# Two-layer hybrid decoder trunk: the first product of quarter 0 with seven half-size products on half of its blocks

## The chip, the cores and the metric

The kernel runs on the 8 cores of one Trainium2 chip. Each core computes one of the 8 sequences of the batch, with its own copy of all weights; the cores do not talk to each other. The metric is the device time in microseconds of the slowest core. Before the change the median of 3 runs is 2606.76 us (2603.13 to 2606.96).

## What is computed

Two layers; each is a mixer and a squared-ReLU MLP (shortened from the reference):

```python
h = rms_norm(x, norm1_g[l])
proj = einsum('bsd,dc->bsc', h, w_in[l])            # 1024 -> 2048
a_out = spatial_gating(...)                         # gMLP, chunks of 128 positions
b_out = conformer_conv(...)                         # GLU, depthwise conv of width 31, LayerNorm, silu
x = x + einsum('bsc,cd->bsd', concat([a_out, b_out]), w_out[l])
h = rms_norm(x, norm2_g[l])
f = square(relu(einsum('bsd,df->bsf', h, w_ff1[l])))   # 1024 -> 4096
x = x + einsum('bsf,fd->bsd', f, w_ff2[l])             # 4096 -> 1024
```

and a last `rms_norm`. x is 4096 positions by 1024 channels for each core.

## The kernel before

**Passes.** A pass `i` is one layer on one block of 1024 positions; there are 8 (0 to 7), and even ones are layer 0. The channels lie on the partitions, the positions are the columns, in two column halves `tt` of 512. X (float32) is the residual, H the normalised input (bf16), F the squared hidden values (bf16), W a ring of 8 weight slots of 1 MB, `ps` the 8 banks of PSUM. All of a pass's work is queued on five engines in an order written out by hand; they wait for each other through semaphores.

**The MLP.** The 4096 hidden channels are worked in four quarters `q` of 1024 (8 blocks `hc` of 128). In quarters 1 to 3 the first product is done in seven half-size products instead of eight (Strassen-Winograd): `p1` to `p7`, each 4 matmuls of 512 columns (`multiply`, L609 to L613), for each pair of blocks `j` and `4 + j`. They need sums of the parts of H (`tile_sum`, L1459: `hsum` 3 and 2 in VN, 4 in GP, 1 in place in H) and sums of the weights (in passes 0 and 1 made by VectorE in `weight_sum` and written to DRAM, afterwards loaded). A PSUM bank is shared along the chain: ScalarE copies a partial result out (`copy_s1`, `copy_s2`, `copy_s5`), TensorE adds the next product to the bank, VectorE adds bank and copy (`c11`, `c12`, `c22`) and ScalarE or VectorE makes relu and square. Quarter 0 does its first product with 8 direct groups of 8 matmuls for each column half (`ff1_mm`, L568 to L579, matmul on L575); ScalarE makes the relu, and VectorE (`ff1_mul`, L1435) or ScalarE the square. `relus_on_vector` says how many of a half's first blocks VectorE takes.

From pass 2 on the second product of quarters 0 to 2 is in seven products too (`x1` to `x7`), with sums of F (`f_sum`, L1515, groups of four operations); in passes 2 and 3 VectorE also makes the sums of its weights, later passes load them. In passes 0 and 1 and in quarter 3 the second product is direct (`ff2_part`, L768).

**Around the place of the change.** The output projection ends the mixer; VectorE adds its banks to X (L1428), ScalarE squares X (L969), TensorE sums the squares over the channels with a matrix of ones (`norm_sum`, L413: four products for the second column half), ScalarE makes the reciprocal root (L978, L980) and VectorE scales to H (`norm_h`, L1268). `ff1` of the first half runs meanwhile. The six PSUM banks of the MLP go round in a queue (`idle`): a group takes the oldest and waits until its last reader is done; a `p1` or `p5` keeps its bank until `p4` or `p3`.

**Weights.** POOL issues the loads in the order of `fills_of`, each into the slot of the fill 8 places before, after that one is used and (passes 0 to 3) written to DRAM by SP. Loads from the float32 weights are in passes 0 and 1 only.

**Taps.** In passes 0 and 1 VectorE also expands the convolution's taps (L1303, L1311; four groups of five operations a pass).

## Time and profile before

| | |
|---|---|
| median of 3 runs | 2606.76 us |
| the profiled execution's own time | 2606.74 us |
| its span, slowest core | 2605.7 us |
| spans of the 8 cores | 2593.3 to 2605.7 us |
| TensorE busy | 2517.5 us (97%), 12201 matmuls recorded |
| VectorE busy | 1749.7 us (67%) |
| ScalarE busy | 1172.0 us (45%) |
| `ps<-H,W` on L575 (the direct first product) | 222.9 us, 1000 recorded |

A few per cent of the matmul records are missing, so counts are a little low (L575 runs 1024 times). PE is TensorE, DVE is VectorE, ACT is ScalarE, SP is SyncE. A matmul of 512 columns is recorded with 379 ns, but the next one starts before it ends.

### The profile page before, as it was taken

To read this page: it belongs to the slowest core of one execution; us is meant where nothing else is said; L and a number is where in the kernel's file an instruction comes from. 1 tells how busy PE (TensorE), PEld (TensorE's weight loads), DVE (VectorE), ACT (ScalarE), POOL (GpSimd) and SP (SyncE) were. 2 spreads that over 40 slices of the span, in tenths; PEclk is the share of its full clock that TensorE was granted. 3 is DMA by queue.
4 is the path that set the end of the run, shared out by engine and by line. 5 is a ranking of instruction groups with operands and counts; after the bars stand their busy time and mean duration, and the time that the engine had idled before them with its cause. 6 is when DMAs were issued, how large, how long until landed. Compare 5 with 4: busy or idle time off the path is not lost.

```text
span 2605.7 us, 39658 instructions; the slowest of 8 cores (2593.3 to 2605.7 us)
## 1 busy us (share of the span) xinstructions
PE 2517.5 (97%) x12201; PEld 1201.1 (46%) x12427; DVE 1749.7 (67%) x2820; ACT 1172.0 (45%) x1973; POOL 150.8 (6%) x256
## 2 busy tenths in 40 slices
PE   7999999999999999999999999999999999999997
PEld 2544445444454444544445444544445444454443
DVE  4655567555767775677766776567766677656876
ACT  3542345423564344543556344363444633455324
POOL 2000000000000000000000000000000000000000
PEclk9999999999999999999999999999999999999999
DMA  9898958998563343433457144243446523433322
GB/s 196 197 207 183 208 113 203 208 210 201 205 218 146 121 179 114 141 133 148 162 183 259 65 178 170 98 148 131 156 139 218 187 107 145 153 107 122 146 106 97
DMA packets 156986, 417.44 MB, mean 160 GB/s; under 512 B 9712, under 2 KB 87664, under 8 KB 124656
## 3 DMA queue, kind: packets, MB, share of 16 engines
q0 software_dynamic: 73504, 231.75, 32.0%
q1 hardware_dynamic: 83280, 183.14, 21.2%
q8 instruction: 109, 1.79, 0.3%
q14 instruction: 93, 0.76, 0.1%
HBM read 350.89 MB, written 110.10 MB: 177 GB/s over the span
## 4 chain that ended last, share of the span: by engine, by line
PE 86%; DVE 6%; issue 3%; DMA 2%; ACT 2%; SPq 0%; DVEq 0%; POOL 0%; ACTq 0%; POOLq 0%
PE ps L611 29%; PE ps L768 15%; PE ps L557 7%; PE ps L575 7%; PE ps L517 4%; PE ps L486 4%; PE ps L428 4%; PE ps L437 4%; PE ps L705 2%; PE ps L496 2%; PE ps L714 2%; PE ps L413 2%; PE ps L695 2%; DVE X L1579 2%; PE ps L684 1%
## 5 line engine op out<-in xcount | busy, mean ns | idle before, releaser
L1579 DVE TENSOR_TENSOR X<-ps,X 128x512 f32<-128x512 f32 x504 | 339.2, 689 | 103.5 <-PE ps L611 66.9
L768 PE MATMUL ps<-F,W 128*128 128x512 bf16 x1756 | 390.4, 379 | 1.9
L611 PE MATMUL ps<-H,W 128*128 128x512 bf16 x1498 | 363.8, 379 | 2.0
L1091 ACT ACTIVATE SQ<-ps 128x512 f32<-128x512 f32 x96 | 57.3, 597 | 584.3 <-PE ps L611 584.3
L768 PEld LDWEIGHTS ps<-F,W 128*128 128x128 bf16 x1792 | 175.3, 98 | 211.4
L1649 DVE TENSOR_TENSOR X<-ps,X 128x512 f32<-128x512 f32 x224 | 151.8, 688 | 135.5 <-PE ps L768 135.1
L557 PE MATMUL ps<-MIX,W 128*128 128x512 bf16 x1024 | 230.3, 383 | 11.2 <-DMA MIX<-gad 8.7
L611 PEld LDWEIGHTS ps<-H,W 128*128 128x128 bf16 x1536 | 150.1, 98 | 181.5 <-issue 1.8
L575 PE MATMUL ps<-H,W 128*128 128x512 bf16 x1000 | 222.9, 379 | 3.6 <-DVE H L1268 2.3
L611 PE MATMUL ps<-VN,W 128*128 128x512 bf16 x759 | 196.1, 379 | 0.5
L1888 POOL DMA_DIRECT2D W<-wbd x162 | 85.5, 531 | 1759.8 <-PE ps L611 767.9
L1268 DVE SCALAR_TENSOR_TENSOR H<-X,PV,NSD 128x512 bf16<-128x512 f32 x208 | 145.4, 749 | 47.5 <-ACT NSD L980 47.5
L611 PE MATMUL ps<-GP,W 128*128 128x512 bf16 x660 | 170.8, 379 | 2.1 <-DVE X L1579 1.8
L557 PEld LDWEIGHTS ps<-MIX,W 128*128 128x128 bf16 x1024 | 100.4, 99 | 134.9 <-issue 20.8
L575 PEld LDWEIGHTS ps<-H,W 128*128 128x128 bf16 x1024 | 99.5, 98 | 125.7 <-issue 9.0
L1428 DVE TENSOR_TENSOR X<-ps,X 128x512 f32<-128x512 f32 x128 | 83.7, 686 | 76.2 <-PE ps L557 75.9
L969 ACT ACTIVATE VN<-X 128x512 bf16<-128x512 f32 (+1 forms) x120 | 73.0, 628 | 136.1 <-DVE X L1428 73.4
L517 PE MATMUL ps<-GP,W 128*128 128x256 bf16 x1024 | 127.9, 273 | 1.6 <-issue 1.0
L611 PEld LDWEIGHTS ps<-VN,W 128*128 128x128 bf16 x768 | 74.3, 98 | 93.1 <-issue 5.3
L486 PE MATMUL ps<-W,H 128*128 128x512 bf16 x488 | 114.0, 379 | 1.3
L1545 DVE TENSOR_TENSOR RT<-ps,RT 128x512 f32<-128x512 f32 x96 | 66.4, 692 | 72.0 <-PE ps L611 72.0
L496 PE MATMUL ps<-H,W 128*128 128x512 bf16 x496 | 112.3, 379 | 0.8
(153 smaller groups left out, 3625.4 us busy)
## 6 DMA issues: line engine op xcount, KB each, us to landing
W<-wbd POOLq DMA_DIRECT2D x162, 1024.0 KB, 7.0
wbd<-W SPq DMA_DIRECT2D x56, 1024.0 KB, 10.6
W<-w_ff POOLq DMA_DIRECT2D x32, 1024.0 KB, 23.1
W<-tapd SPq DMA_DIRECT2D x24, 1024.0 KB, 5.6
X<-xT SPq DMA_DIRECT2D x64, 256.0 KB, 12.1
outT<-X SPq DMA_DIRECT2D x16, 1024.0 KB, 4.3
W<-std POOLq DMA_DIRECT2D x30, 512.0 KB, 5.7
MIX<-xT SPq DMA_DIRECT2D x48, 256.0 KB, 6.1
```

What stands on the lines that cost most here:

```text
L428: pe.matmul(bank(bv), lhsT=W[:, sv, dc, gi * 128:(gi + 1) * 128], rhs=H[:, dc, tsl(tt)], start=(dc == 0), stop=(dc == 7))
L437: mm = pe.matmul(bank(bg), lhsT=W[:, sg, dc, gi * 128:(gi + 1) * 128], rhs=H[:, dc, tsl(tt)], start=(dc == 0), stop=(dc == 7))
L486: mm = pe.matmul(bank(b), lhsT=H[:, dc, tc * 128:(tc + 1) * 128], rhs=W[:, s, dc, :], start=(dc == 0), stop=(dc == 7))
L496: mm = pe.matmul(bank(b), lhsT=W[:, s, dc, cc * 128:(cc + 1) * 128], rhs=H[:, dc, tsl(tt)], start=(dc == 0), stop=(dc == 7))
L517: mm = pe.matmul(o, lhsT=lhs, rhs=GP[:, gi, a, HALO - q:HALO - q + NM], start=(q == 0), stop=(q == NQ - 1))
L557: mm = pe.matmul(bank(b), lhsT=W[:, s, kc, (dco % 4) * 128:(dco % 4 + 1) * 128], rhs=mixv(kc, tt), start=(kc == 0), stop=(kc == 7))
L575: mm = pe.matmul(bank(b), lhsT=W[:, s, dc, (hc % 4) * 128:(hc % 4 + 1) * 128], rhs=H[:, dc, tsl(tt)], start=(dc == 0), stop=(dc == 7))
L611: mm = pe.matmul(bank(b), lhsT=lhs[kc], rhs=rhs[kc], start=start and kc == 0, stop=kc == 3, skip_group_check=True)
L768: mm = pe.matmul(bank(b), lhsT=W[:, s, hc, (dco % 4) * 128:(dco % 4 + 1) * 128], rhs=Fb[:, tt, hc, :], start=first and hc == hcs[0], stop= ...
L1268: dve.scalar_tensor_tensor(out=ho, in0=xa, scalar=pvc(O_G1 if n == "n1" else O_G2, l * 8 + dc), in1=ns, op0=ALU.mult, op1=ALU.mult).then_i ...
L1579: dve.tensor_tensor(out=xs(dco, tt), in0=bank(b), in1=xs(dco, tt), op=ALU.add).then_inc(*done)
L1649: dve.tensor_tensor(out=xs(dco, tt), in0=bank(ff2_bank.get((i, q, tt, dco), 0)), in1=xs(dco, tt), op=ALU.add).then_inc(*C.tick("xf", i, q, ...
```

## The change

In quarter 0 of every pass the hidden blocks 0, 1, 4 and 5 stay direct; blocks 2, 3, 6 and 7 are made by the seven products, `j` = 2 and 3. So `ff1` has 4 groups for each column half, and `p1`/`p2` of j = 2, 3 stand between the halves, the rest behind them. The weight sums for two pairs of blocks are half as wide and fill one slot, `s0`, a new fill of each pass: made by VectorE in passes 0 and 1 (`half_weight_sum`, 128x1024 each) and written to DRAM by SP, loaded by POOL afterwards. The sum of squares of the second column half is queued behind the first `ff1` group instead of the second. VectorE takes 2 of 4 direct blocks (1 in passes 2 and 3). Quarter 0's second product starts in the same order as those of quarters 1 and 2, and `weight_sum` 4 of the second product moves behind `u(3)`. Apart from that, five operations of tap expansion move in pass 0 from the convolution to before the first gate (the others of the convolution go into the gates); the last normalisation of the program has a buffer of its own, and the last 2 MB go out in four stores of 512 KB instead of two of 1 MB. A set of semaphores is shared under another name (`x1` for `xm`).

The diff, cut to its core:

```diff
-HC_ORDER = (0, 4, 1, 5, 2, 6, 3, 7)
-
-
-def first_in_seven(q):
-    return q >= 1
+HC_ORDER = (0, 4, 1, 5)
+
+
+def first_in_seven(q, hc):
...
-    return 1 if LI <= i < 2 * LI else 4
+    return 1 if LI <= i < 2 * LI else 2
...
-            out += [("w1", q, 0), ("w1", q, 1)]
+            out += [("w1", q, 0), ("w1", q, 1), ("s0", q)]
         return out + [("w2", q, 0), ("w2", q, 1)]
-    out += [("w1", q, 0), ("s1", q), ("w1", q, 1)] if q else [("w1", q, 0), ("w1", q, 1)]
+    out += [("w1", q, 0), ("s1", q), ("w1", q, 1)] if q else [("w1", q, 0), ("w1", q, 1), ("s0", q)]
     out.append(("t", q))
...
-        return ("product", ("p2", "p4")[fill[2]], i, q, 3) if first_in_seven(q) else ("ff1", i, q, 1, 4 * fill[2] + 3)
+        return ("product", ("p2", "p4")[fill[2]], i, q, 3) if q or fill[2] else ("ff1", i, q, 1, 1)
+    if kind == "s0":
+        return ("product", "p7", i, q, 3)
...
+            if which == 1 and q == 0:
+                if name in ("s1", "s2", "s3", "s4"):
+                    part = tapflat(slot_of(i, "s0", 0))[:, (int(name[1]) - 1) * 1024:int(name[1]) * 1024]
+                    return [part[:, kc * 256 + (j - 2) * 128:kc * 256 + (j - 1) * 128] for kc in range(4)]
+                slot, k = slot_of(i, "w1", 0, int(name in ("a21", "a22"))), int(name in ("a12", "a22"))
+                return [W[:, slot, 4 * k + kc, j * 128:(j + 1) * 128] for kc in range(4)]
...
+            elif which == 1 and q == 0:
+                weights_in(i, "s0", 0)
...
             x6(i, q, 0)
-            if q:
-                x2(i, q, 2)
-                x2(i, q, 3)
+            x2(i, q, 2)
+            x2(i, q, 3)
...
                 ff1_mm(i, 0, hc)
-                if k == 1:
+                if k == 0:
                     norm_sum(i, "n2", 1, "u")
+            for j in (2, 3):
+                p1(i, 0, j)
+                p2(i, 0, j)
             for hc in HC_ORDER:
                 ff1_mm(i, 1, hc)
+            p6(i, 0, 2)
+            p6(i, 0, 3)
+            p5(i, 0, 2)
+            p7(i, 0, 2)
+            p5(i, 0, 3)
+            p3(i, 0, 2)
+            p4(i, 0, 2)
+            p3(i, 0, 3)
             for q in range(3):
                 if second_in_seven(i, q):
-                    if q == 0:
-                        for j in range(4):
-                            x1(i, q, j)
-                            x2(i, q, j)
-                    else:
-                        x1(i, q, 0)
-                        p7(i, q, 3)
-                        x1(i, q, 1)
...
-                    if q == 0:
-                        for dco in range(8):
-                            ff2_mm(i, q, 0, dco)
-                    else:
-                        ff2_behind_seven(i, q)
+                    ff2_behind_seven(i, q)
...
+            if i == NL - 1 and tt:
+                rstd(i, "nf", tt, NSD[:, 1, :])
+                return
...
-            k = tt * 8 + HC_ORDER.index(hc)
+            k = tt * 4 + HC_ORDER.index(hc)
...
-            for tt in range(2):
-                for k, hc in enumerate(HC_ORDER):
-                    relu(i, tt, hc)
-                    if tt == 0 and k == 1:
-                        n2_rstd(i, 1)
+            relu(i, 0, HC_ORDER[0])
+            n2_rstd(i, 1)
+            for hc in HC_ORDER[1:]:
+                relu(i, 0, hc)
+            copy_s1(i, 0, 2)
+            copy_s1(i, 0, 3)
+            for hc in HC_ORDER:
+                relu(i, 1, hc)
+            copy_s2(i, 0, 2)
+            copy_s2(i, 0, 3)
+            copy_s5(i, 0, 2)
+            copy_s5(i, 0, 3)
+            square_of_sum(i, 0, "s5", "c22", 6)
+            square_of_sum(i, 0, "s2", "c12", 2)
+            relu_c21(i, 0, 2)
+            square_c21(i, 0, 2)
+            square_of_sum(i, 0, "s2", "c12", 3)
+            square_of_sum(i, 0, "s5", "c22", 7)
+            relu_c21(i, 0, 3)
+            square_c21(i, 0, 3)
...
+        def half_weight_sum(i, k):
+            s0, s1, ss = slot_of(i, "w1", 0, 0), slot_of(i, "w1", 0, 1), slot_of(i, "s0", 0)
+
+            def cols(slot, k):
+                return W[:, slot, 4 * k:4 * k + 4, 256:512]
+
+            def total(k):
+                return tapflat(ss)[:, (k - 1) * 1024:k * 1024].rearrange("p (a b) -> p a b", a=4)
+
+            a11, a12, a21, a22 = cols(s0, 0), cols(s0, 1), cols(s1, 0), cols(s1, 1)
+            if k == 1:
+                slot_free(on, i, "s0", 0)
+                on.wait_ge("w%d" % s1, i, ("w1", 0, 1))
+                in0, in1, op = a21, a22, ALU.add
+            elif k == 2:
+                on.wait_ge("w%d" % s0, i, ("w1", 0, 0))
+                on.wait_ge("sums", i, 1, 0, 1)
+                in0, in1, op = total(1), a11, ALU.subtract
+            elif k == 3:
+                in0, in1, op = a11, a21, ALU.subtract
+            else:
+                on.wait_ge("sums", i, 1, 0, 2)
+                in0, in1, op = a12, total(2), ALU.subtract
+            dve.tensor_tensor(out=total(k), in0=in0, in1=in1, op=op).then_inc(*C.tick("sums", i, 1, 0, k))
...
-                on.wait_ge("ff1", i, 0, 1, 7)
+                on.wait_ge("ff1", i, 0, 1, HC_ORDER[3])
...
-            if made:
-                weight_sum(i, 2, q, 4)
...
+            if sums_made(i, 2):
+                weight_sum(i, 2, q, 4)
...
-        for k in range(10):
+        for k in range(15):
...
-            extra = (list(range(5, 15)) if i else list(range(10, 15))) if nb == 0 else []
+            extra = (list(range(5, 15)) if i else list(range(15, 20))) if nb == 0 else []
...
-            if nb == 0:
+            if nb == 0 and i:
...
-            fol = following(4, 9)
-            for hc in range(4):
-                if hc < relus_on_vector(i):
-                    ff1_mul(i, 0, hc)
-                for k in fol[hc]:
-                    if k:
-                        norm_h(i, "n2", 1, k - 1, xs)
-            for hc in range(4):
-                if hc < relus_on_vector(i):
-                    ff1_mul(i, 1, hc)
-                if hc < 3:
-                    tile_sum(i, (3, 2, 4)[hc])
-                if second_in_seven(i, 0):
-                    if hc:
-                        for k in (3, 2, 1, 4):
-                            f_sum(i, 0, k, hc - 1)
-                    if sums_made(i, 2):
-                        weight_sum(i, 2, 0, hc + 1)
+            nv = relus_on_vector(i)
+            ff1_mul(i, 0, 0)
+            norm_h(i, "n2", 1, 0, xs)
+            norm_h(i, "n2", 1, 1, xs)
+            if nv > 1:
+                ff1_mul(i, 0, 1)
+            for dc in range(2, 8):
+                norm_h(i, "n2", 1, dc, xs)
+            tile_sum(i, 3)
+            tile_sum(i, 2)
+            if i < LI:
+                for k in range(1, 5):
+                    half_weight_sum(i, k)
+            c11(i, 0, 2)
+            ff1_mul(i, 1, 0)
+            c11(i, 0, 3)
+            tile_sum(i, 4)
+            if nv > 1:
+                ff1_mul(i, 1, 1)
             if second_in_seven(i, 0):
                 for k in (3, 2, 1, 4):
-                    f_sum(i, 0, k, 3)
+                    f_sum(i, 0, k, 0)
+            tile_sum(i, 1)
+            if sums_made(i, 2):
+                weight_sum(i, 2, 0, 1)
+            if second_in_seven(i, 0):
+                for k in (3, 2, 1, 4):
+                    f_sum(i, 0, k, 1)
+            if sums_made(i, 2):
+                weight_sum(i, 2, 0, 2)
+            c22(i, 0, 2)
+            c12(i, 0, 2)
+            if sums_made(i, 2):
+                weight_sum(i, 2, 0, 3)
+            c21(i, 0, 2)
+            c12(i, 0, 3)
+            if second_in_seven(i, 0):
+                for k in (3, 2, 1, 4):
+                    f_sum(i, 0, k, 2)
+            c22(i, 0, 3)
+            if not second_in_seven(i, 0):
+                c21(i, 0, 3)
             for q in range(3):
                 if second_in_seven(i, q):
                     second_sums(i, q)
                 else:
                     for k in range(16):
                         ff2_add(i, q, k // 8, k % 8)
-                        if q == 0 and k == 1:
-                            tile_sum(i, 1)
...
+                        on.wait_ge("sums", i, 1, 0, 4)
+                        sp.dma_start(out=wbd[i, KEPT_NO[("s0", 0)]],
+                                     in_=tapflat(slot_of(i, "s0", 0))).then_inc(*C.dma("ws%d" % slot_of(i, "s0", 0), i, ("s0", 0)))
...
-        for tt in range(2):
-            for hf in range(2):
-                out_store(NL - 1, tt, hf)
+        for hf in range(2):
+            out_store(NL - 1, 0, hf)
+        for k in range(4):
+            on.wait_ge("fin", NL - 1, 1, 2 * k + 1)
+            sp.dma_start(out=outT.rearrange("(dc p) t -> p dc t", p=128)[:, 2 * k:2 * k + 2, T - 512:T],
+                         in_=X[:, 2 * k:2 * k + 2, tsl(1)]).then_inc(*C.dma("out1%d" % (k // 2), NL - 1))
```

TensorE in pass 0, from the end of the output projection on. `MIX` is the mixer's output, `U` the squares, `VN` and `GP` hold the sums of H. Before:

```order
L557 MATMUL ps<-MIX,W 128x512 x56
L575 MATMUL ps<-H,W 128x512 x16
L413 MATMUL ps<-U,ONESB 128x512 x4
L575 MATMUL ps<-H,W 128x512 x112
L768 MATMUL ps<-F,W 128x512 x128
```

and now:

```order
L559 MATMUL ps<-MIX,W 128x512 x56
L577 MATMUL ps<-H,W 128x512 x8
L415 MATMUL ps<-U,ONESB 128x512 x4
L577 MATMUL ps<-H,W 128x512 x24
L621 MATMUL ps<-H,W 128x512 x16
L577 MATMUL ps<-H,W 128x512 x32
L621 MATMUL ps<-VN,W 128x512 x8
L621 MATMUL ps<-H,W 128x512 x4
L621 MATMUL ps<-VN,W 128x512 x4
L621 MATMUL ps<-H,W 128x512 x8
L621 MATMUL ps<-GP,W 128x512 x4
L621 MATMUL ps<-H,W 128x512 x4
```

The sum of squares has moved ahead by 8 matmuls; L577 is the direct product (64 in all), L621 the seven: `p1`, `p2`, `p1`, `p2`, then behind the second half `p6`, `p6`, `p5`, `p7`, `p5` and `p3`, `p4(2)`, `p3(3)`.

VectorE in pass 0, from the first evicted block of `ff1` on. Before:

```order
L1435 TENSOR_TENSOR F<-ps,SIG 128x512
L1268 SCALAR_TENSOR_TENSOR H<-X,PV,NSD 128x512 x2
L1435 TENSOR_TENSOR F<-ps,RT 128x512
L1268 SCALAR_TENSOR_TENSOR H<-X,PV,NSD 128x512 x2
L1435 TENSOR_TENSOR F<-ps,SIG 128x512
L1268 SCALAR_TENSOR_TENSOR H<-X,PV,NSD 128x512 x2
L1435 TENSOR_TENSOR F<-ps,RT 128x512
L1268 SCALAR_TENSOR_TENSOR H<-X,PV,NSD 128x512 x2
L1435 TENSOR_TENSOR F<-ps,SIG 128x512
L1482 TENSOR_TENSOR VN<-H 128x2048
```

and now:

```order
L1466 TENSOR_TENSOR F<-ps,SIG 128x512
L1298 SCALAR_TENSOR_TENSOR H<-X,PV,NSD 128x512 x2
L1466 TENSOR_TENSOR F<-ps,RT 128x512
L1298 SCALAR_TENSOR_TENSOR H<-X,PV,NSD 128x512 x6
L1538 TENSOR_TENSOR VN<-H 128x2048
L1538 TENSOR_TENSOR VN<-VN,H 128x2048
L1513 TENSOR_TENSOR W<-W 128x1024 x4
L1577 TENSOR_TENSOR SQ<-ps,SQ 128x512
L1580 SCALAR_TENSOR_TENSOR F<-SQ 128x512
L1466 TENSOR_TENSOR F<-ps,SIG 128x512
L1577 TENSOR_TENSOR SQ<-ps,SQ 128x512
L1580 SCALAR_TENSOR_TENSOR F<-SQ 128x512
```

The two tile sums stand directly behind the last `norm_h`, then the four half-width weight sums (L1513), then `c11(2)` (L1577, L1580), the first multiply of the second half and `c11(3)`. In pass 4 the order is the same without L1513.

VectorE in pass 4, behind tile sum 1 (L1571 is `f_sum`, L1601 `c22`, L1595 `c12`, L1588 `c21`, L1633 the additions to X). Before, the sums of F stood in these rows, followed by tile sum 1 among the additions:

```order
L1515 TENSOR_TENSOR U<-F 128x512
L1515 TENSOR_TENSOR U<-U,F 128x512
L1515 TENSOR_TENSOR F<-F 128x512
L1515 TENSOR_TENSOR GP<-F,U 128x512
L1579 TENSOR_TENSOR X<-ps,X 128x512 x14
L1482 TENSOR_TENSOR H<-H 128x4x512
L1579 TENSOR_TENSOR X<-ps,X 128x512 x14
```

and now:

```order
L1601 TENSOR_TENSOR RT<-ps,RT 128x512
L1595 TENSOR_TENSOR SIG<-ps,SIG 128x512
L1588 TENSOR_TENSOR F<-ps,NSD 128x512
L1595 TENSOR_TENSOR SIG<-ps,SIG 128x512
L1571 TENSOR_TENSOR U<-F 128x512
L1571 TENSOR_TENSOR U<-U,F 128x512
L1571 TENSOR_TENSOR F<-F 128x512
L1571 TENSOR_TENSOR GP<-F,U 128x512
L1601 TENSOR_TENSOR RT<-ps,RT 128x512
L1633 TENSOR_TENSOR X<-ps,X 128x512 x3
```

`c22(3)`, the second L1601, stands behind `c21(2)`, `c12(3)` and a group of f sums.

## Rows read from the trace of the kernel before

**Rows 1.** The page: its span and the chain that ended last, by engine.

```profile
span 2605.7 us, 39658 instructions; the slowest of 8 cores (2593.3 to 2605.7 us)
...
PE 86%; DVE 6%; issue 3%; DMA 2%; ACT 2%; SPq 0%; DVEq 0%; POOL 0%; ACTq 0%; POOLq 0%
```

**Rows 2.** Timeline of PE, pass 4: start us, us, engine, line, operands, count [idle before].

```profile
1442.47 1.54 PE L575 MATMUL ps<-H,W 128*128 128x512 bf16 x6
1444.29 2.12 PE L575 MATMUL ps<-H,W 128*128 128x512 bf16 x9 [0.29 <-DVE H L1268]
1446.25 1.03 PE L413 MATMUL ps<-U,ONESB 128*128 128x512 bf16 x4
1447.11 24.34 PE L575 MATMUL ps<-H,W 128*128 128x512 bf16 x110
...
1476.19 1.02 PE L695 MATMUL ps<-F,W 128*128 128x512 bf16 x4 [0.42 <-DVE X L1579]
...
1480.97 1.02 PE L611 MATMUL ps<-U,W 128*128 128x512 bf16 x4 [1.17 <-DVE X L1579]
...
1488.34 0.81 PE L611 MATMUL ps<-GP,W 128*128 128x512 bf16 x3 [0.30 <-DVE X L1579]
...
1528.31 1.89 PE L695 MATMUL ps<-F,W 128*128 128x512 bf16 x8 [0.32 <-DVE X L1579]
```

**Rows 3.** Timeline of ACT, pass 4: squares, Exp, and a relu with its next.

```profile
1444.84 1.23 ACT L969 ACTIVATE U<-X 128x512 bf16<-128x512 f32 x2 [1.90 <-DVE X L1428]
...
1448.55 0.63 ACT L980 ACTIVATE NSD<-NSD 128x512 f32<-128x512 f32 x1
...
1503.55 0.62 ACT L1118 ACTIVATE SIG<-SIG 128x512 f32<-128x512 f32 x1
...
1504.80 0.61 ACT L1118 ACTIVATE RT<-RT 128x512 f32<-128x512 f32 x1
```

**Rows 4.** Timeline of DVE, pass 4: the first `norm_h`; a `c11` and its successor.

```profile
1449.35 1.41 DVE L1268 SCALAR_TENSOR_TENSOR H<-X,PV,NSD 128x512 bf16<-128x512 f32 x2 [1.93 <-ACT NSD L980]
...
1504.86 0.69 DVE L1521 TENSOR_TENSOR SQ<-ps,SQ 128x512 f32<-128x512 f32 x1 [0.24 <-PE ps L611]
...
1506.27 0.42 DVE L1515 TENSOR_TENSOR U<-F 128x512 bf16<-128x512 bf16 x1
```

**Rows 5.** Timeline of DVE, pass 2: eight `norm_h`, tile sum, first f sum, next weight sum.

```profile
815.63 5.39 DVE L1268 SCALAR_TENSOR_TENSOR H<-X,PV,NSD 128x512 bf16<-128x512 f32 x8 [1.93 <-ACT NSD L980]
...
829.37 1.22 DVE L1482 TENSOR_TENSOR VN<-VN,H 128x2048 bf16<-128x2048 bf16 x1
...
837.11 0.42 DVE L1515 TENSOR_TENSOR U<-F 128x512 bf16<-128x512 bf16 x1
...
838.65 1.22 DVE L1457 TENSOR_TENSOR W<-W 128x2048 bf16<-128x2048 bf16 x1
```

**Rows 6.** Timeline of PE, pass 2: waits in the second product of quarters 0, 1.

```profile
842.95 1.02 PE L695 MATMUL ps<-F,W 128*128 128x512 bf16 x4 [0.90 <-DVE X L1579]
...
896.12 1.89 PE L695 MATMUL ps<-F,W 128*128 128x512 bf16 x8 [1.16 <-DVE X L1579]
```

**Rows 7.** Groups of PE by line: the products for the convolution's mean.

```profile
L525 PE MATMUL ps<-CS,NEGJ 128*128 128x256 bf16 x32 | 8.7, 272 | 3.1 <-DVE CS L1348 3.1
```

**Rows 8.** Timeline of DVE, the end: the last eight `final_x`.

```profile
2595.93 5.39 DVE L1285 SCALAR_TENSOR_TENSOR X<-X,PV,NSF 128x512 f32<-128x512 f32 x8 [1.67 <-ACT NSF L980]
```

**Rows 9.** Windows: length, busy of PE, PEld, DVE, ACT, POOL, PEclk, DMA share, GB/s.

```profile
2596.00:2598.00 2.00, 0.00 (x0) 0.00 (x0) 2.00 (x4) 0.00 (x0) 0.00 (x0) 0.50 1.01 381
2598.00:2600.00 2.00, 0.00 (x0) 0.00 (x0) 2.00 (x5) 0.00 (x0) 0.00 (x0) 0.50 0.24 91
460.00:463.50 3.50, 0.50 (x2) 0.26 (x3) 0.00 (x0) 0.00 (x0) 0.11 (x1) 0.51 0.86 301
154.50:183.40 28.90, 28.47 (x130) 12.80 (x132) 17.13 (x24) 16.07 (x27) 0.88 (x1) 1.00 1.10 213
```

**Rows 10.** Timeline of PE, pass 1: the output projection behind the gathers.

```profile
463.00 8.34 PE L557 MATMUL ps<-MIX,W 128*128 128x512 bf16 x29 [3.70 <-DMA MIX<-gad]
```

99 lines of the change are left out of this document (48 added, 51 removed).

## The prediction

> **What bounds the kernel now.** I read the chain that ended last first: PE holds 86% of it, so TensorE is the bound and only two things count, how many matmuls it issues and how long it waits [rows 1]. Then TensorE's timeline of pass 4 around the changed place. Its 110 recorded (112 real) products of `ff1` take 24.34 us less the last one's tail, so one costs 0.216 us. It waits only in short pieces: 0.29 for `H`, then 0.42, 1.17 and 0.30 in quarter 0's second product [rows 2]. Then ScalarE's and VectorE's timelines of the same pass, for the moments at which things become ready [rows 3, 4], and for the prices of VectorE's operations [rows 4, 5].
>
> Passes are of three kinds: A (0 and 1, VectorE makes the weight sums of the first product), B (2 and 3, VectorE makes those of the second), C (4 to 7, nothing is made). Below, 0 is the start of `ff1` in a pass (1442.47 in pass 4).
>
> **What is removed.** Four products of 64x8 instead of eight blocks: per pass 128 `ff1` matmuls become 64 + 7 x 2 x 4 = 120. 8 fewer x 0.216 = 1.73 us, in 8 passes 13.8 us. All of it is on TensorE's path.
>
> **The sum of squares moves ahead (all passes).** It stood behind 16 `ff1` matmuls and started at 1446.25, just when it could. Its last operand is a square that ScalarE ends at 1444.84 + 1.23 = 1446.07, that is at 3.60, and nothing in the change makes that earlier [rows 2, 3]. Now only 8 matmuls stand ahead: `ff1` ends at 1.82 + 0.22 = 2.04, the four products would end at 2.90, and end at 3.60 + 0.15 + 0.22 = 3.97. A wait of 1.06 us more per pass, 8.5 us in all. The reciprocal root now ends about 5.74 instead of 6.7 (Exp began at 1448.55) and the first `norm_h` starts at 5.9 [rows 3, 4].
>
> **VectorE's queue behind it, kind C.** Prices from start to start: `norm_h` 5.39/8 = 0.67, a 128x2048 sum 1.14 (1.22, of which the next one hides 0.08), one f_sum group of four 838.65 - 837.11 = 1.54, taken as 1.6, `c11` 1506.27 - 1504.86 = 1.41, one operation on a PSUM bank 0.60 (0.69 less what the next hides) [rows 4, 5]. After two `norm_h` (7.23) the multiply of hc 1 waits for TensorE (3.97 + 16 x 0.216) and its relu: 8.39. Then 8.99; six `norm_h` 12.98; two tile sums 15.36; `c11(2)`, whose first half frees a PSUM bank at 16.05; multiply 17.37; `c11(3)`'s first half 18.06. TensorE, at 3.97 + 40 x 0.216 = 12.61 for the second half of the columns, wants these two banks at 16.07 and 17.80: a wait of 0.3. Then `c11` ends 18.78, tile sum 4 at 19.92, multiply 20.52, f_sum group 22.12, and only then tile sum 1, which lands at 23.34. TensorE has done both `p6` at 19.83 + 1.73 = 21.56 and stands with `p5(2)` until 23.4: 1.85. The next place is `p4(3)`. It needs `c22(3)`, which stands behind `c21(2)` (ready when ScalarE has gone through two relu-and-square pairs of 1.25 each [rows 3] and a relu: 30.05), `c12(3)` and a whole f_sum group: done 33.54, against 32.05 for TensorE: 1.55. The last block of F (`c21(3)`) then costs 0.55. In exchange the old start of the second product goes, 0.42 + 1.17 + 0.30 = 1.89, and the order of quarters 1 to 3 comes, which waits 0.32 there [rows 2]; I keep 0 of it since `u(0)` is ready in my walk. Sum of C: -1.73 + 1.06 + 0.30 + 1.85 + 1.55 + 0.55 - 1.89 = +1.7 us, four passes +6.8.
>
> **Kind A.** The same queue, with the four 128x1024 sums between the tile sums and `c11(2)`. No row shows that size: above 0.42 (a 128x512 one) and below 1.14 from start to start, I take 0.60 + 0.12 for a dependence, 2.5 in all. `c11(2)` frees its bank at 18.57 instead of 16.05: TensorE waits 2.55 at its third `ff1` group, 0.28 at the fourth and 0.24 at `p5(2)`, and 0.95 at `p4(3)`. There was nothing to win at the second product. Sum: -1.73 + 1.06 + 2.55 + 0.28 + 0.24 + 0.95 = +3.35, two passes +6.7. The bounds of the four sums (1.7 to 4.6 in all) make this +5.1 to +10.9.
>
> **Kind B.** VectorE has one multiply instead of two per half, so its chain is 1.4 us ahead (`c11(2)` frees its bank at 14.3) and the banks are free in time. `p5(2)` waits 0.05, `p4(2)` 1.02 (a weight sum stands ahead of `c22(2)`), `x2(2)` 0.3, `x4(0)` 0.2. Old waits there: 0.90 + 1.17 + 0.30 = 2.37 [rows 2, 6]. Sum: -1.73 + 1.06 + 1.57 - 2.37 = -1.5. Besides, weight sum 4 moves behind `u(3)`: the wait of 1.16 in quarters 1 and 2 [rows 6] falls to the 0.32 of C, and about 0.4 comes back at `x4(0)`: -0.8. Two passes: -4.6.
>
> **Head and tail.** In pass 0 the tap expansion leaves the convolution. TensorE waited 3.1 us for `CS` in passes 0 and 1 together, two waits each [rows 7]; pass 1 keeps its own: -1.6. The five extra ones at the head lie in VectorE's idle time before the first gate. At the end the last eight `final_x` no longer wait for their buffer: 1.67 [rows 8]. But the stores behind them fill the queue (share 1.01, 381 GB/s, 2.75 us for 1 MB), which stood idle only for three quarters of 2 us, 1.5 us [rows 9]; that is all there is to win: -1.5, bounds 0 and -2.9.
>
> [...]
>
> The extra slot `s0` adds 1 MB of traffic per pass. In passes 0 and 1 the engines are full (share 1.10 beside `ff1` [rows 9]), so it pushes later loads back by some 5 us (213 GB/s); the weights of quarter 1 have that slack. 0, upper bound 5 us.
>
> **Sum.** +6.8 + 6.7 - 4.6 - 1.6 - 1.5 = +5.8 us on a span of 2605.7, whose execution took 2606.74, within 0.02 us of the median of the runs. Forecast 2612.5 us.
>
> **Rivals.**
> 1. *Faster: VectorE keeps up in kind C.* Everything hangs on tile sum 1 being there at 21.56 and `c22(3)` at 32.05. If VectorE's chain is shorter by 1.8 us (sums overlapping, the multiply not waiting), 3.4 us per pass go, and the same in A gives 2: 4 x 3.4 + 2 x 2 = 17.6, so 2595. For it: quarters 1 to 3 carry the same operations per block with waits of 0.32 only. Against: from 8.4 to 23.3 the walk finds no idle time of VectorE at all.
> 2. *The clock.* In pass 1 a wait of 3.70 us was followed by a granted clock of 0.51, the 1.2 GHz level, where it had been 2.4 [rows 9, 10]. The wait of 2.55 in A could do that. 3.4 us at half speed cost 1.7; two passes: 2616. Against: the waits of 1.17 left it at full.
> 3. *Loads late in passes 0 and 1* by the 5 us above, once: 2617 to 2618.
> 4. *The 1.06 does not come back as it looks:* ScalarE's earlier root shortens a later wait by up to half, or the gathers of pass 0, for which this core waits, start earlier: -4, 2608.
>
> The Trainium skill (TensorE: Matmul & The Clock Gate, "HAM oscillation — how this bites in real kernels") says that waits for other engines throttle the array and that products then run at half rate. That is rival 2; the trace agrees for the long wait, and shows nothing for one of 2.5.
>
> **How the numbers follow.** A measurement of this kernel tells 0.2% (5.2 us) from no change. The forecast has 0.45, rival 1 0.22, rival 2 0.13, rival 3 0.08, rival 4 0.12. The forecast's own spread (2607 to 2619) puts a little over half of it beyond +5.2. Slower: 0.25 + 0.13 + 0.08 = 0.46. Same: 0.20 + 0.12 + 0.02 = 0.34. Faster: 0.20. Range 2596 to 2620: it takes in nearly all of rival 1, and A's and the tail's bounds, and leaves out the chance that none of the new waits comes.
>
> **What would show it.** In pass 4: the sum of squares waiting about 1 us for ScalarE's `U` in every pass; `p5(2)` (H operands, behind two VN groups) waiting 1.9 for VectorE's sum; `p4(3)` waiting 1.5; second product's first `x6` without wait. In pass 0: the third `ff1` group of the second column half waiting 2.5 for `SQ`; the `CS` waits gone. If `p5(2)` and `p4(3)` show under 0.3 each, rival 1 holds; if the granted clock falls beside `ff1` in passes 0 and 1, rival 2. The forecast is wrong if the time is below 2601.

## The result, and the profile of the changed kernel

The changed kernel takes 2631.49 us (median of 5 runs) against 2605.94 us (median of 5) for the kernel before: 1.0099 times as long, 95% interval 1.0087 to 1.0111. So it is slower, by 25.5 us, where 5.8 were forecast; 2631.5 lies outside the range 2596 to 2620. In some executions one die ran at a lower granted clock and the time was longer whatever the kernel; ratios, and the times given for experiments below, leave these out.

The page of the changed kernel: the span, the chain that ended last, and three of the costliest groups, whose last column is what the engine waited for ahead of them.

```profile
span 2631.1 us, 39973 instructions; the slowest of 8 cores (2615.3 to 2631.1 us)
...
PE 83%; DVE 8%; issue 4%; ACT 2%; DMA 2%; DVEq 0%; POOL 0%; SPq 0%; ACTq 0%; POOLq 0%
...
L621 PE MATMUL ps<-H,W 128*128 128x512 bf16 x1792 | 429.2, 379 | 7.0 <-DVE H L1538 6.8
L777 PE MATMUL ps<-F,W 128*128 128x512 bf16 x1792 | 397.8, 381 | 9.5 <-DVE X L1696 9.5
...
L577 PE MATMUL ps<-H,W 128*128 128x512 bf16 x512 | 121.0, 387 | 10.1 <-DVE SQ L1577 7.4
```

PE fell from 86% of the chain to 83%, DVE rose from 6% to 8% [rows 1]. Among the new waits for VectorE are the seven products' fifth, which waits for tile sum 1 (L1538), the third `ff1` group, which waits for `c11` (L1577), and the second product's direct groups (L777), which wait 9.5 us for an add into X (L1696). The last was in no line of the prediction.

Next TensorE in pass 4, around the changed place. Every wait of the walk is there.

```profile
1453.30 1.75 PE L577 MATMUL ps<-H,W 128*128 128x512 bf16 x7
1455.34 0.38 PE L577 MATMUL ps<-H,W 128*128 128x512 bf16 x1 [0.29 <-DVE H L1298]
1455.55 0.59 PE L415 MATMUL ps<-U,ONESB 128*128 128x512 bf16 x2
1456.66 0.38 PE L415 MATMUL ps<-U,ONESB 128*128 128x512 bf16 x1 [0.51 <-ACT U L980]
1457.26 0.38 PE L415 MATMUL ps<-U,ONESB 128*128 128x512 bf16 x1 [0.22 <-ACT U L980]
...
1470.04 3.89 PE L577 MATMUL ps<-H,W 128*128 128x512 bf16 x16 [0.30 <-DVE SQ L1577]
1473.76 1.89 PE L621 MATMUL ps<-VN,W 128*128 128x512 bf16 x8
1477.35 1.02 PE L621 MATMUL ps<-H,W 128*128 128x512 bf16 x4 [1.70 <-DVE H L1538]
...
1487.49 1.02 PE L621 MATMUL ps<-GP,W 128*128 128x512 bf16 x4 [1.34 <-DVE RT L1601]
...
1491.08 0.59 PE L705 MATMUL ps<-F,W 128*128 128x512 bf16 x2 [0.41 <-DVE F L1588]
```

And the place that the prediction did not look at: TensorE in quarter 3's second product, passes 4 and 5, with VectorE ahead of the first of them.

```profile
1647.75 3.61 PE L777 MATMUL ps<-F,W 128*128 128x512 bf16 x16 [1.12 <-DVE X L1696]
...
1966.81 5.30 PE L777 MATMUL ps<-F,W 128*128 128x512 bf16 x16 [2.63 <-DVE X L1696]
...
1645.07 0.69 DVE L1696 TENSOR_TENSOR X<-ps,X 128x512 f32<-128x512 f32 x1 [0.44 <-PE ps L777]
1646.80 0.69 DVE L1696 TENSOR_TENSOR X<-ps,X 128x512 f32<-128x512 f32 x1 [1.03 <-PE ps L777]
```

The add at 1646.80 is that of the eighth group of the first column half. It ends at 1647.49, and only then does the next group start: it uses the very bank that this add reads. The 16 products at 1966.81 take 5.30 us where those at 1647.75 take 3.61: 1.7 us more. That is the clock, as these windows of the changed kernel show (busy of PE, PEld, DVE, ACT, POOL, granted clock, DMA share, GB/s):

```profile
175.10:178.60 3.50, 3.46 (x9) 1.30 (x10) 3.39 (x5) 0.00 (x0) 0.00 (x0) 0.53 1.15 135
...
509.50:513.00 3.50, 3.44 (x9) 1.29 (x10) 3.37 (x5) 0.00 (x0) 0.00 (x0) 0.54 1.24 228
...
1647.70:1651.00 3.30, 3.25 (x16) 1.57 (x17) 0.69 (x1) 0.51 (x1) 0.00 (x0) 1.00 0.00 0
1966.80:1970.20 3.40, 3.39 (x10) 1.31 (x11) 0.16 (x1) 0.47 (x1) 0.00 (x0) 0.57 0.90 256
```

These windows stand behind waits of 3.25 us (pass 0, ending 175.14), 2.90 (pass 1, ending 509.56), 1.12 (pass 4) and 2.63 (pass 5). Behind the one of 1.12 the clock stays at 2.4 GHz and 16 products are recorded in 3.3 us. Behind the others it is near 0.5, the 1.2 GHz level, and 9 or 10 products are recorded in the same time: at the low clock eight products follow each other by 0.43 us in place of 0.216, which is the 1.7 us. The clock fell so on all eight cores in passes 0, 3 (behind 2.52 us) and 5, and on five of them in pass 1.

The best instrument here is the length of a pass, from one start of `ff1` to the next, as the median over the eight cores of one profiled execution. Cores of the kernel before agree in passes 1 to 6 within some 0.2 us, apart from where the clock falls on some of them, while whole spans differ by 12 us, which come from pass 0 and its gathers. So the first two columns are loose: between kernels whose work up to the end of pass 0 is the same, their medians differ by 1 to 2 us. The differences below are of the unrounded figures.

| us | start of pass 0 | p0 | p1 | p2 | p3 | p4 | p5 | p6 | p7 to end |
|---|---|---|---|---|---|---|---|---|---|
| before | 150.8 | 326.7 | 323.4 | 315.2 | 318.5 | 312.7 | 316.2 | 313.1 | 221.5 |
| changed | 151.8 | 331.0 | 328.5 | 313.8 | 320.6 | 316.0 | 322.3 | 316.3 | 223.3 |
| difference | +1.0 | +4.2 | +5.1 | -1.4 | +2.1 | +3.3 | +6.1 | +3.2 | +1.8 |

### The profile page after: what moved, and what is told of

It reads as the page before. It is cut to its first block, busy times and chain, and to the rows that moved or that the text cites. A ratio compares the mean times of both kernels' runs of the same rounds, so it can differ in the third digit from the quotient of the medians.

```text
span 2631.1 us, 39973 instructions; the slowest of 8 cores (2615.3 to 2631.1 us)
## 1 busy us (share of the span) xinstructions
PE 2530.2 (96%) x12363; PEld 1194.5 (45%) x12363; DVE 1787.9 (68%) x2880; ACT 1185.5 (45%) x2001; POOL 153.4 (6%) x262
## 4 chain that ended last, share of the span: by engine, by line
PE 83%; DVE 8%; issue 4%; ACT 2%; DMA 2%; DVEq 0%; POOL 0%; SPq 0%; ACTq 0%; POOLq 0%
PE ps L621 31%; PE ps L777 14%; PE ps L559 7%; PE ps L519 5%; PE ps L488 4%; PE ps L430 4%; PE ps L439 4%; PE ps L715 2%; PE ps L705 2%; DVE H L1298 2%; PE ps L694 2%; PE ps L498 2%; PE ps L724 2%; PE ps L415 2%; PE ps L577 1%
## 5 line engine op out<-in xcount | busy, mean ns | idle before, releaser
L621 PE MATMUL ps<-H,W 128*128 128x512 bf16 x1792 | 429.2, 379 | 7.0 <-DVE H L1538 6.8
L777 PE MATMUL ps<-F,W 128*128 128x512 bf16 x1792 | 397.8, 381 | 9.5 <-DVE X L1696 9.5
L1633 DVE TENSOR_TENSOR X<-ps,X 128x512 f32<-128x512 f32 x504 | 339.4, 689 | 96.2 <-PE ps L621 61.8
L1105 ACT ACTIVATE SQ<-ps 128x512 f32<-128x512 f32 x112 | 66.7, 596 | 561.6 <-PE ps L621 561.6
L777 PEld LDWEIGHTS ps<-F,W 128*128 128x128 bf16 x1792 | 175.9, 98 | 225.3 <-issue 17.6
L621 PEld LDWEIGHTS ps<-H,W 128*128 128x128 bf16 x1792 | 174.8, 98 | 220.0 <-issue 10.9
L1696 DVE TENSOR_TENSOR X<-ps,X 128x512 f32<-128x512 f32 x224 | 151.7, 688 | 144.0 <-PE ps L777 143.9
L621 PE MATMUL ps<-VN,W 128*128 128x512 bf16 x896 | 228.6, 379 | 0.0
L621 PE MATMUL ps<-GP,W 128*128 128x512 bf16 x736 | 188.8, 379 | 10.3 <-DVE RT L1601 8.7
L621 PEld LDWEIGHTS ps<-VN,W 128*128 128x128 bf16 x896 | 86.8, 98 | 108.2 <-issue 5.3
L1601 DVE TENSOR_TENSOR RT<-ps,RT 128x512 f32<-128x512 f32 x112 | 77.4, 691 | 80.3 <-PE ps L621 80.2
L577 PE MATMUL ps<-H,W 128*128 128x512 bf16 x512 | 121.0, 387 | 10.1 <-DVE SQ L1577 7.4
L621 PEld LDWEIGHTS ps<-GP,W 128*128 128x128 bf16 x736 | 70.9, 98 | 100.2 <-issue 17.1
L430 PE MATMUL ps<-H,W 128*128 128x512 bf16 x472 | 112.8, 382 | 2.0 <-DVE MIX L1325 2.0
```

What stands on the lines that cost most here:

```text
L430: pe.matmul(bank(bv), lhsT=W[:, sv, dc, gi * 128:(gi + 1) * 128], rhs=H[:, dc, tsl(tt)], start=(dc == 0), stop=(dc == 7))
L577: mm = pe.matmul(bank(b), lhsT=W[:, s, dc, (hc % 4) * 128:(hc % 4 + 1) * 128], rhs=H[:, dc, tsl(tt)], start=(dc == 0), stop=(dc == 7))
L621: mm = pe.matmul(bank(b), lhsT=lhs[kc], rhs=rhs[kc], start=start and kc == 0, stop=kc == 3, skip_group_check=True)
L777: mm = pe.matmul(bank(b), lhsT=W[:, s, hc, (dco % 4) * 128:(dco % 4 + 1) * 128], rhs=Fb[:, tt, hc, :], start=first and hc == hcs[0], stop= ...
L1633: dve.tensor_tensor(out=xs(dco, tt), in0=bank(b), in1=xs(dco, tt), op=ALU.add).then_inc(*done)
L1696: dve.tensor_tensor(out=xs(dco, tt), in0=bank(ff2_bank.get((i, q, tt, dco), 0)), in1=xs(dco, tt), op=ALU.add).then_inc(*C.tick("xf", i, q, ...
```

## Experiments

### The bank list

Ahead of the last half of quarter 3's second product the order of PSUM banks is not what the rotation gives but a list written out by hand. Noting which group used which bank last showed that in passes 2 to 7 of the kernel before, the half ahead ends with banks 4 and 3, and in the changed kernel with banks 0 and 5, since quarter 0's takes have another count. The list begins with 5.

```diff
-            idle.extend((5, 2 if i < LI else 4, 0, 1, 2, 3, 4, 5))
+            idle.extend((5, 2, 0, 1, 2, 3, 4, 5) if i < LI else (2, 4, 0, 1, 2, 3, 4, 5))
```

> The changed kernel with one line edited: in passes 2 to 7 the list of PSUM banks that the last half of quarter 3's second product takes begins with banks 2 and 4 in place of 5 and 4. Theory: quarter 0's takes now have another count, so bank 5 is the one whose reader in VectorE's queue comes last, and the first group of that half waits for it. The six waits (1.01, 2.52, 1.12, 2.63, 1.12, 1.13 us) go; by the spacing of the weight loads they cost 1.4 to 1.5 us in passes 2, 4, 6 and 7 and 2.9 in passes 3 and 5, and in these two the 3.4 us at the lower clock (1.7 us each) go too: 14.9 us in all, from 2631.5 to about 2616.6. Rival: VectorE is late there with every bank (its queue is behind by that much); then the wait passes to the next group, under 4 us are gained, 2628 or more.

Measured: ratio to the kernel before 1.0045 (1.0027 to 1.0063), 2615.2 us. The six waits are gone; in pass 4 TensorE runs through:

```profile
1629.79 13.54 PE L777 MATMUL ps<-F,W 128*128 128x512 bf16 x62
1643.17 1.03 PE L415 MATMUL ps<-VN,ONESB 128*128 128x512 bf16 x4
1644.03 6.21 PE L777 MATMUL ps<-F,W 128*128 128x512 bf16 x28
```

Passes 2 to 7 are 1.2, 4.3, 1.3, 4.5, 1.3 and 1.3 us shorter than in the changed kernel, 13.9 in all. That is more than half of the whole loss. Even so repaired, the kernel is 11.7 us slower than the one before by the ratio, twice the 5.8 of the forecast. The theory's figure was 14.9, because it took a wait's price from the spacing of the weight loads, idle time plus 0.35. The load behind comes early by 0.19 again, so a wait costs its idle time plus 0.16 (1.12 + 0.16 = 1.28; 2.63 + 0.16 + 1.7 = 4.49).

The same mismatch in the kernel before, with nothing else changed (bank 3 is the last to be read there):

```diff
-            idle.extend((5, 2 if i < LI else 4, 0, 1, 2, 3, 4, 5))
+            idle.extend((5, 2, 0, 1, 2, 3, 4, 5) if i < LI else (3, 4, 0, 1, 2, 3, 4, 5))
```

> The kernel before, with one line edited: in passes 2 to 7 the list of PSUM banks for the last half of quarter 3's second product begins with bank 3 in place of 5. Bank 3 is there the one of the eighth group of the half ahead, so the last to be read. Theory: this alone makes the six waits that the changed kernel has there, 1.1 us in passes 2, 4, 6, 7 (1.5 with the restart) and 2.5 in 3 and 5 (2.9, and 1.7 for 3.4 us at the lower clock): +14 to +15 us, 2620 to 2621. Rival: these waits came from VectorE being later in the changed kernel; then the list costs the kernel before under 4 us, 2610 or less.

Measured: 1.0051 (1.0036 to 1.0066), 2618.1 us. Passes 2 to 7 are 1.2, 4.3, 1.3, 4.5, 1.3 and 1.3 us longer than before, to a tenth what the changed kernel lost there. So the wait belongs to the list, not to VectorE being later. Two cores of this run give a clean view of the clock. In pass 5 both wait 2.63 us at the same place; on core 2 the clock stays, on core 1 it falls. First core 2 (timeline, then its windows in passes 3 and 5), then core 1.

```profile
1956.29 3.61 PE L768 MATMUL ps<-F,W 128*128 128x512 bf16 x16 [2.63 <-DVE X L1649]
...
1321.70:1325.10 3.40, 3.39 (x11) 1.36 (x12) 0.69 (x1) 0.59 (x1) 0.00 (x0) 0.67 0.97 325
1956.30:1959.70 3.40, 3.40 (x16) 1.62 (x17) 0.69 (x1) 0.46 (x1) 0.00 (x0) 1.00 1.02 255
...
1946.15 4.08 PE L768 MATMUL ps<-F,W 128*128 128x512 bf16 x12 [2.63 <-DVE X L1649]
...
1946.20:1949.60 3.40, 3.40 (x12) 1.36 (x13) 0.69 (x1) 0.42 (x1) 0.00 (x0) 0.68 0.86 272
```

The same wait at the same instruction does or does not pull the clock down. At this size the 1.7 us is a chance, not a certainty.

### Undoing single steps of the new order

The sums that release banks, ahead of the tile sums and half weight sums:

```diff
+            c11(i, 0, 2)
+            c11(i, 0, 3)
             tile_sum(i, 3)
             tile_sum(i, 2)
...
-            c11(i, 0, 2)
             ff1_mul(i, 1, 0)
-            c11(i, 0, 3)
             tile_sum(i, 4)
```

> The changed kernel with the two sums that release the banks of the first half-size products (c11 of blocks 2 and 3) ahead of the tile sums and of the half weight sums in VectorE's queue, in all passes. Theory: in passes 0 and 1 the third group of ff1 waits 3.25 and 2.90 us only because of this order, and the clock then falls for 3.4 us; both go, (3.6 + 1.7) and (3.25 + 1.7) us; in passes 4 to 7, where VectorE has no gap from its last normalizations to its last tile sum, the 0.30 us wait goes and comes back at block 2's fifth product, no gain. Sum about -10, 2621 us. Rival: the tile sums are late now also in passes 0 and 1, and the sixth product waits 1.5 to 3 us: gain 2 to 6 us, 2625 to 2629.

Measured: 1.0099 (1.0078 to 1.0121), 2629.9 us, no different from the changed kernel. Pass 1 on TensorE, and VectorE ahead of it:

```profile
507.22 1.89 PE L621 MATMUL ps<-VN,W 128*128 128x512 bf16 x8 [0.41 <-DVE W L1513]
511.78 1.02 PE L621 MATMUL ps<-H,W 128*128 128x512 bf16 x4 [2.68 <-DVE H L1538]
...
505.38 2.68 DVE L1513 TENSOR_TENSOR W<-W 128x1024 bf16<-128x1024 bf16 x4
507.98 0.69 DVE L1466 TENSOR_TENSOR F<-ps,SIG 128x512 bf16<-128x512 f32 x1
508.58 1.22 DVE L1538 TENSOR_TENSOR GP<-H,VN 128x2048 bf16<-128x2048 bf16 x1
509.71 0.69 DVE L1466 TENSOR_TENSOR F<-ps,RT 128x512 bf16<-128x512 f32 x1
510.31 1.22 DVE L1538 TENSOR_TENSOR H<-H 128x2048 bf16<-128x2048 bf16 x1
```

The wait of 2.90 us at `ff1` is gone and stands, with 0.41 + 2.68, at `p6` and `p5`. VectorE works without a gap up to tile sum 1, and TensorE meets its end at one place or another. The rival was right that the wait comes back at the products behind; not even its gain of 2 to 6 us can be told from none. The order within the full stretch is nearly worthless.

Tile sum 1 ahead of the F sums of block 0, and `c22(3)` ahead of those of block 2:

```diff
+            tile_sum(i, 1)
             if second_in_seven(i, 0):
                 for k in (3, 2, 1, 4):
                     f_sum(i, 0, k, 0)
-            tile_sum(i, 1)
...
+            c22(i, 0, 3)
             if second_in_seven(i, 0):
                 for k in (3, 2, 1, 4):
                     f_sum(i, 0, k, 2)
-            c22(i, 0, 3)
```

> The changed kernel with two moves in VectorE's queue: tile sum 1 ahead of the four F sums of block 0, and c22 of block 3 ahead of the F sums of block 2. It touches passes 2 to 7. Theory: the wait of 1.70 us at block 2's fifth product and that of 1.34 us at block 3's fourth in passes 4 to 7 are set by this order; each wait costs 0.35 us more than its idle time, so up to 3.7 us a pass go, of which the F sums, now 1.2 us later, may give back 0.5: -13 in passes 4 to 7 and about -2 in 2 and 3, 2617 us. Rival: VectorE is the bound of this stage, its order only says which product waits; then the waits come back at the second product of quarter 0, and less than 4 us are gained, 2628 or more.

Measured: 1.0092 (1.0074 to 1.011), 2627.7 us: 2 to 4 us less than the changed kernel, as the rival has it, though the two intervals overlap. By the pass lengths (cores 4 to 7 here), in passes 4, 5 and 6 1.4 to 1.5 us go per pass, not 3.2: the waits at `p5(2)` and `p4(3)` go, but the second product's `x2` now waits 1.93 us for `c21(3)`, behind the F sums. Pass 2 is 3.4 us longer. Tile sum 1 is made in place in H, so in its new place it stands 1.21 us until TensorE has read H for the last `ff1` group, and everything behind it, with the weight sums and `c22(2)`, comes 1.2 us later and meets a TensorE that is no later: `p4(2)` waits 2.22 us instead of 0.69, and the clock fell. Pass 3 waits 2.23 at the same place on the same core with the clock at full. The row of tile sum 1 in pass 2, then the windows behind the two waits:

```profile
834.63 1.23 DVE L1538 TENSOR_TENSOR H<-H 128x2048 bf16<-128x2048 bf16 x1 [1.21 <-PE ps L577]
...
841.90:845.30 3.40, 3.35 (x11) 1.36 (x12) 2.32 (x3) 3.13 (x6) 0.00 (x0) 0.70 0.98 382
1159.00:1162.50 3.50, 3.33 (x16) 1.59 (x17) 2.44 (x4) 3.11 (x6) 0.00 (x0) 1.00 0.94 380
```

The sum of squares back behind the second `ff1` group:

```diff
-                if k == 0:
+                if k == 1:
                     norm_sum(i, "n2", 1, "u")
```

> The changed kernel with the norm's sum of squares back behind the second group of ff1, in all passes. The two waits inside it (0.52 and 0.22 us, 1.19 us a pass by the spacing of the weight loads, 9.5 us in all) go. Theory: everything behind it on VectorE comes 0.5 to 1.2 us later, and the third group of the second half (passes 0, 1) or block 2's fifth product (passes 4 to 7) waits that much longer, so that the net is -1 to -5 us, 2626 to 2630 us. Rival, as the prediction's sum took it: the term is a loss of its own, and going back gains all of it, 2622 us.

Measured: 1.0092 (1.0076 to 1.0108), 2628.4 us; passes 0 and 1 0.4 and 0.1 us shorter, passes 4 to 6 0.2 to 0.3 shorter, passes 2 and 3 0.6 and 0.5 longer. The two waits inside the sum of squares go, and the third group of the second half waits 0.84 us longer in pass 4. Most of the 1.06 us a pass comes back, as the theory said. It was a real wait, but not a cost of its own.

Tap expansion of pass 0 as before:

```diff
-        for k in range(15):
+        for k in range(10):
             taps(0, k)
...
-            extra = (list(range(5, 15)) if i else list(range(15, 20))) if nb == 0 else []
+            extra = (list(range(5, 15)) if i else list(range(10, 15))) if nb == 0 else []
...
-            if nb == 0 and i:
+            if nb == 0:
                 for k in range(15, 17):
...
-            if nb == 0 and i:
+            if nb == 0:
                 for k in range(17, 20):
```

> The changed kernel with the tap expansion of pass 0 as before (ten operations at the head, five in the gates, five in the convolution). Theory: the waits for CS come back in pass 0 (1.6 us), but TensorE then waits that much less for the gathers, which end no sooner: 2631.5, within 1 us. Rival, as the prediction's sum took it: 1.6 us slower, 2633.1.

Measured: 1.0095 (1.0078 to 1.0111), 2629.6 us: the same within the interval, and `ff1` of pass 0 starts at 151.3 against 151.8. The group of the convolution's mean on TensorE, first in the changed kernel, then with the taps back:

```profile
L527 PE MATMUL ps<-CS,NEGJ 128*128 128x256 bf16 x32 | 8.7, 272 | 1.9 <-DVE CS L1379 1.8
```

```profile
L527 PE MATMUL ps<-CS,NEGJ 128*128 128x256 bf16 x32 | 8.7, 272 | 3.7 <-DVE CS L1379 3.6
```

The wait came back in full (3.1 in the kernel before [rows 7]) and the time did not change. Right behind stand TensorE's waits for the gathers. First the changed kernel, 2.85 and 2.02 us, then the kernel before, 2.09 and 1.06:

```profile
130.68 0.38 PE L559 MATMUL ps<-MIX,W 128*128 128x512 bf16 x1 [2.85 <-DMA MIX<-gad]
133.08 8.72 PE L559 MATMUL ps<-MIX,W 128*128 128x512 bf16 x29 [2.02 <-DMA MIX<-gad]
...
131.31 0.38 PE L557 MATMUL ps<-MIX,W 128*128 128x512 bf16 x1 [2.09 <-DMA MIX<-gad]
132.75 7.93 PE L557 MATMUL ps<-MIX,W 128*128 128x512 bf16 x29 [1.06 <-DMA MIX<-gad]
```

The unchanged time and these sums (4.9 against 3.2 us) fit that what goes at `CS` comes back here. Each is a single core, though, and these waits differ from core to core, so that is not shown more closely.

Two small edits alone, in the kernel before:

```diff
-            if made:
-                weight_sum(i, 2, q, 4)
...
                 u(i, q, 3)
+                if sums_made(i, 2):
+                    weight_sum(i, 2, q, 4)
...
+            if i == NL - 1 and tt:
+                rstd(i, "nf", tt, NSD[:, 1, :])
+                return
```

with the last `final_x` reading that buffer and the four last stores.

> The kernel before with two of the small edits alone: the last normalization's own buffer with its four stores, and weight sum 4 of the second product behind u(3) in quarters 1 and 2 of passes 2 and 3. Theory, as in the prediction: the tail gains 1.5 us, passes 2 and 3 gain 0.8 each: -3.1, 2602. Rival: the stores take back the tail's gain, and the weight sum's wait only moves: no change, 2605.

Measured: 1.0003 (0.9982 to 1.0024); that interval cannot tell. The pass lengths can: passes 2 and 3 are 1.2 us shorter each, the last stretch 1.5, passes 1, 4, 5 and 6 the same within 0.1. Pass 0, which these edits don't touch, is 1.4 us shorter too, so much does it vary. Both gains are real, 3.9 us together where 3.1 were expected.

### Taking load off VectorE's full stretch

If VectorE's work between the root and tile sum 1 is the bound, only moving work out of that stretch can help. There are gaps ahead of it (VectorE waits for the root and two relus) and behind it. First passes 0 and 1 alone, together with the list of the first experiment:

```diff
+            if i < LI:
+                half_weight_sum(i, 1)
             ff1_mul(i, 0, 0)
+            if i < LI:
+                half_weight_sum(i, 2)
             norm_h(i, "n2", 1, 0, xs)
             norm_h(i, "n2", 1, 1, xs)
+            if i < LI:
+                half_weight_sum(i, 3)
...
             if i < LI:
-                for k in range(1, 5):
-                    half_weight_sum(i, k)
+                half_weight_sum(i, 4)
```

> The changed kernel with the list that begins with banks 2 and 4, and in passes 0 and 1 with three of the four half weight sums moved into VectorE's gaps ahead of the second half's normalization; nothing else. Theory: the third group of ff1 waits about 1.2 us in place of 3.25 and 2.90, and the clock no longer falls behind it: 2 x (2.0 + 1.7) = 7.4 us less than with the list alone (2616), 2608.7. Rival: the sums push the normalization back by as much as they take (2 us): the wait stays as it is and so does the low clock, 2616.

Measured: 1.0021 (1.001 to 1.0032), 2610.4 us, 4.8 us less than with the list alone. In pass 1:

```profile
500.67 3.89 PE L577 MATMUL ps<-H,W 128*128 128x512 bf16 x16 [0.90 <-DVE SQ L1577]
504.40 1.89 PE L621 MATMUL ps<-VN,W 128*128 128x512 bf16 x8
506.44 1.02 PE L621 MATMUL ps<-H,W 128*128 128x512 bf16 x4 [0.16 <-issue]
```

The wait is 0.90 instead of 2.90, and the 16 products take 3.89 us, so the clock held. Pass 1 is 3.1 us shorter, pass 0 2.7 by the medians (theory 3.7 each). The wait is 2.0 us shorter in pass 1, and the clock's part comes to 1.1 instead of the 1.7 of the theory; the account of the clock below says why.

Then all of it, in passes 4 to 7 too:

```diff
+            if q == 0 and i >= 2 * LI:
+                c21(i, q, 3)
             f_sum(i, q, 3, 3)
...
             for dc in range(2, 8):
                 norm_h(i, "n2", 1, dc, xs)
...
+                c11(i, 0, 2)
+                tile_sum(i, 3)
+                tile_sum(i, 2)
+                c11(i, 0, 3)
+                ff1_mul(i, 1, 0)
...
+                ff1_mul(i, 1, 1)
+                tile_sum(i, 1)
+                if C_:
+                    tile_sum(i, 4)
+                    for k in (3, 2):
+                        f_sum(i, 0, k, 0)
+                c22(i, 0, 2)
+                if C_:
+                    for k in (1, 4):
+                        f_sum(i, 0, k, 0)
+                c12(i, 0, 2)
+                if C_:
+                    for k in (3, 2, 1, 4):
+                        f_sum(i, 0, k, 1)
+                c21(i, 0, 2)
+                c12(i, 0, 3)
+                c22(i, 0, 3)
```

(`C_` is passes 4 to 7.)

> The changed kernel with the list that begins with banks 2 and 4, and with VectorE's queue around quarter 0 in another order. Passes 0 and 1: three of the four half weight sums stand in VectorE's gaps ahead of the second half's normalization, the sums that release banks ahead of the tile sums. Passes 4 to 7: tile sum 1 ahead of tile sum 4, the F sums of blocks 0 and 1 in the gaps behind it, c22 of block 3 ahead of the F sums of block 2, c21 of block 3 ahead of the F sums of block 3. Theory: VectorE has 3.4 us of gaps ahead of its full stretch and 3.9 behind it, so that most waits of the stage go: in passes 4 to 7 of 2.05, 1.69, 0.76, 0.65 and 0.46 us about 4 us a pass, in passes 0 and 1 about 2 us and the low clock, 3.7: 16 + 7.4 less than with the list alone (2616), about 2593. Rival: VectorE's work in the stage is the bound, whatever its order, and what goes at one product comes back at the next: under half of it, 2604 or more.

Measured: 0.9976 (0.9965 to 0.9987), 2598.8 us: faster than both kernels, and 16.4 us under the list alone (18 by the ratios). Passes 4, 5 and 6 are 2.9, 2.8 and 2.7 us shorter than with the list alone. Behind the sum of squares TensorE in pass 4 now waits at two places only:

```profile
1473.96 0.59 PE L705 MATMUL ps<-F,W 128*128 128x512 bf16 x2 [0.71 <-DVE F L1588]
...
1476.35 1.89 PE L705 MATMUL ps<-F,W 128*128 128x512 bf16 x8 [0.94 <-DVE X L1633]
```

Against the theory of 2593 it is 6 short. A second round at these two places and at two in passes 0 and 1:

```diff
             v1(i, q, 0)
             v1(i, q, 1)
+            if q == 0 and i >= 2 * LI:
+                c21(i, q, 3)
+                f_sum(i, q, 3, 3)
+                f_sum(i, q, 2, 3)
+                u(i, q, 0)
+                v1(i, q, 2)
+                u(i, q, 1)
+                f_sum(i, q, 1, 3)
+                v1(i, q, 3)
...
-                if A_:
-                    half_weight_sum(i, 4)
-                    tile_sum(i, 4)
                 ff1_mul(i, 1, 1)
                 tile_sum(i, 1)
+                if A_:
+                    half_weight_sum(i, 4)
+                    tile_sum(i, 4)
```

(`A_` is passes 0 and 1, where `c22(3)` also goes ahead of `c12(3)`.)

> The kernel with both repairs, and VectorE's queue reordered at three further places. Passes 4 to 7: c21 of block 3 behind two x adds, then the F sums 3 and 2 of block 3 and the add that frees bank 6, the rest behind. Passes 0 and 1: tile sum 1 ahead of the fourth half weight sum and tile sum 4; c22 of block 3 ahead of c12 of block 3. Theory: of the waits of 1.06 and 1.29 us at the second x2 group and behind it about 1.8 a pass go, 7 us in all; in passes 0 and 1 of 1.58 and 0.98 about 1.5 a pass, 3 in all: from 2598.8 to about 2589. Rival: VectorE has no more slack in quarter 0 and the waits move on into the products behind: 2596 or more.

Measured: 0.9958 (0.9944 to 0.9972), 2594.7 us, the lowest of all, though its interval touches that of the version ahead. Passes 0 and 1 gained 1.8 and 1.3 us, as in the theory; passes 4 to 6 nothing (+0.2, -0.2, -0.6), as in the rival. In pass 4 the two waits shrank and a third came up behind them:

```profile
1466.59 0.59 PE L705 MATMUL ps<-F,W 128*128 128x512 bf16 x2 [0.16 <-DVE F L1588]
...
1469.25 1.02 PE L705 MATMUL ps<-F,W 128*128 128x512 bf16 x4 [0.17 <-DVE X L1633]
1471.12 1.02 PE L621 MATMUL ps<-U,W 128*128 128x512 bf16 x4 [0.84 <-DVE X L1633]
```

And the sum of squares once more, now that VectorE's queue was eased (one line, on the kernel ahead of this last one):

```diff
-                if k == 0:
+                if k == 1:
                     norm_sum(i, "n2", 1, "u")
```

> The kernel with both repairs (bank list and the new order of VectorE's queue) and the norm's sum of squares back behind the second ff1 group. Theory: with VectorE's queue eased, the two waits in the sum of squares (0.8 and 0.38 us by the spacing of the weight loads) are now a cost of their own in passes 4 to 7; moving it back gains them, and VectorE's chain, 0.5 us later, costs 0.3 to 0.9 again at tile sum 1: -2 to -5 us in all, 2594 to 2597. Rival: the chain from the root to tile sum 1 is still what the stage waits for, and all of it comes back: no change, 2598.8.

Measured: 0.9981 (0.9964 to 0.9999), 2599.1 us, against 2598.8: no change. Passes 4 to 6 are 0.3 to 0.4 us shorter, passes 2 and 3 0.6 longer. The rival held again.

## Why the prediction was wrong, and where it was right

The ledger, in us, from the pass lengths:

| step | forecast | measured | from |
|---|---|---|---|
| passes 4 to 7 without the bank wait | +6.8 | +2.0 +1.7 +1.9 +2.0 = +7.6 | list repaired, tail taken out |
| passes 2 and 3 without it | -4.6 | -2.6 -2.2 = -4.8 | same |
| passes 0 and 1 | +6.7 | +4.2 +5.1 = +9.3 | changed against before |
| tail | -1.5 | -1.5 | last stretch of the small edits alone |
| start of pass 0 | -1.6 | +1.0 (cores differ by 10) | taps back: no difference |
| wait for the bank in passes 2 to 7 | not there | +13.9 | list repaired |
| sum | +5.8 | +25.5 | |

**The step that failed.** The sum added up quarter 0 and its surroundings, and for the rest of the pass took the kernel before, since no instruction there is changed. One was changed in what it uses: the hand-written list of banks is in phase with the takes ahead of it, and quarter 0 shifted the phase. It reads `5, 4, 0, 1, ...` in both kernels, so the diff does not show it. It had no term for this, and 13.9 of the missing 19.7 us are this. The rest is passes 0 and 1 (2.6), the start (2.6, within its noise) and small differences. It is shown from both sides: repairing one line gives 13.9 back, and breaking the same line in the kernel before costs the same in each pass. The waits in 3 and 5 are longer because VectorE has more queued ahead of its last add there (`norm_h` of the pass behind stand among the adds).

**The clock** was rival 2, at 0.13, and it did fall in passes 0 and 1. The argument against it, that waits of 1.17 left the clock at full, said nothing of one of 2.55. But that the predicted +3.35 and 1.7 for the clock make +5.05, where pass 1 measured +5.1, is luck. On three cores the clock stayed at full there, and pass 1 costs +4.0. Of its parts, the waits behind the sum of squares add up to 4.0 as predicted (2.90, 0.12, 0.17 and 0.82 for 2.55, 0.28, 0.24 and 0.95), and each costs 0.16 more than its idle time, four times 0.16, with no old waits to cancel it. Where the clock falls, it costs 1.1 us more, not 1.7, since the small waits behind it then vanish. Core 2 (clock falls), then core 5 (it stays), at the third `ff1` group and at `p5(2)`:

```profile
509.56 5.30 PE L577 MATMUL ps<-H,W 128*128 128x512 bf16 x16 [2.90 <-DVE SQ L1577]
516.44 1.02 PE L621 MATMUL ps<-H,W 128*128 128x512 bf16 x4
...
498.47 3.89 PE L577 MATMUL ps<-H,W 128*128 128x512 bf16 x16 [2.90 <-DVE SQ L1577]
504.25 1.02 PE L621 MATMUL ps<-H,W 128*128 128x512 bf16 x4 [0.17 <-issue]
```

From the one to the other it is 6.88 us on core 2 and 5.78 on core 5. Waits in passes 3 and 5 came to 2.5 and 2.6 us too, and there, with no wait close behind, the whole 1.7 is lost. So some 5.6 us of the loss are clock, 3.4 of them within the 13.9 of the bank list. The prediction's own case was looser than it reads, too: its window of low clock, 460.0 to 463.5, lies almost wholly inside the wait that ends at 463.00; that the clock was still low behind it shows only in the 8.34 us of the 29 products there [rows 9, 10].

The Trainium skill (TensorE: Matmul & The Clock Gate, "HAM oscillation — how this bites in real kernels") describes waits for DMA that throttle the array, so that the next products run at half rate. The traces agree for most waits of 2.5 to 3.3 us, here for VectorE, though not for each of them.

**Kind C** was right in mechanism and size. The walk had `p5(2)` waiting 1.85, `p4(3)` 1.55, the third and fourth `ff1` group 0.3 and the last block of F 0.55; the rows have 1.70, 1.34, 0.30 and 0.41. The walk put tile sum 1's end at 23.34 after the start of `ff1`; it ended at 1477.10 - 1453.30 = 23.8. Every wait costs 0.16 more than its idle time, old ones as well [rows 2], so in kind C this cancels nearly. **Kind B** was right, with the weight sum's part at 1.2 a pass rather than 0.8 and the rest at about -1.2 rather than -1.5.

**Rival 1**, that VectorE keeps up, is refuted as the changed kernel stands. It holds in part once VectorE's work is spread: then passes 4 to 6 are 0.6 to 1.3 us shorter than before.

**The sum of squares** costs TensorE the 1.06 us of the walk in every pass (1456.66 - 1455.55 and 1457.26 - 1456.66, less three products). But as a term by itself it was mis-stated: put back, most of it reappears in another wait. The sum was right only because the walk carried the earlier root through VectorE's queue.

**The head** did not come. The waits for `CS` went, by 1.3 us, and TensorE then stood longer for the gathers; with the taps back the time is the same. The prediction counted the wait that goes and did not ask what is late next, though the gathers' wait stood in its rows of pass 1 [rows 10]. **The tail** came to the tenth: the 1.67 us wait of `final_x` is gone and from the start of the last product to the end it is 12.4 us instead of 13.9. No run came near its bound of -2.9. The traffic of `s0` shows nowhere: TensorE's only waits for a weight load stand at the very first products of pass 0.

What stays open: why the same wait of 2.2 or 2.6 us pulls the clock down on one core or in one pass and not in another; and whether TensorE's last 1 us per pass in passes 4 to 7 is to be had by a better order still or by less work on VectorE.

## What to carry to other kernels

When a change alters how many buffers a rotation hands out, look for every fixed order further on that was matched to the old phase. Its text is unchanged in the diff, and it can cost more than the change itself. Where an engine off the chain works without a gap over a stretch, price its whole stretch: moving single instructions in it only moves the wait, while moving work into gaps ahead of it or behind it gains. TensorE's products saved are then an upper bound: 1.73 us a pass were saved here, and even in the best version about 1 of it arrives in passes 4 to 6 and none in 0 and 1, where VectorE also makes the weight sums.

## What the hardware showed

- A wait just above 2 us can cost nearly double. In the profiled executions here (100 cores' traces, from the first `ff1` to shortly before the end, each fall of the clock put down to the longest wait beside it) the clock fell to 1.2 GHz, mostly for 3.4 us, at 3 of 1669 waits of 0.6 to 1.7 us, at 29 of 86 of 1.8 to 2.4, at 79 of 113 of 2.4 to 2.8, and at 80 of 92 of 2.9 to 4.8. A fall of 3.4 us costs up to 1.7, less where a short wait close behind takes it up (1.1 in pass 1). A wait that is sized from other rows to 2.5 us is thus better priced with most of that than put among the rivals.
- A wait of TensorE costs its idle time in the timeline plus 0.16 us: the product ahead is recorded with 0.379 us but would have let the next start after 0.216.
- With eight cores, pass lengths resolve 0.1 to 0.2 us in a single profiled execution (not in pass 0, whose start hangs on the gathers), while medians of five runs resolve 3 to 5 us.
